# Attended sums of the sample in four groups of 32 output rows instead of one

### Which function is being tuned?

```python
def mla_attend(q_lat, q_rope, c_kv, k_rope, q_pos, k_pos):
    s = (jnp.einsum('bqhl,bkl->bhqk', q_lat, c_kv)
         + jnp.einsum('bqhr,bkr->bhqk', q_rope, k_rope)).astype(jnp.float32) * SM_SCALE
    mask = k_pos[None, :] <= q_pos[:, None]
    s = jnp.where(mask[None, None], s, -jnp.inf)
    p = jax.nn.softmax(s, axis=-1).astype(c_kv.dtype)
    return jnp.einsum('bhqk,bkl->bqhl', p, c_kv)
```

### What was edited?

The sums of each group of 32 query rows now go to that group's own 32 rows of the bank, so the bank holds 128 rows. The new tokens' product is added to the first group. A new constant, row_spread (128x128, 64 KB), gives each of the 128 rows the total of its query, VectorE divides 128 rows, and the last turn multiplies by own_query's selection matrix (128x32, four identities on top of each other) in place of the identity, which adds the four groups while it turns them.

```diff
@@ sample_stage
-        new_mask, own_query = sb("new_mask", [ROWS, SAMPLE]), sb("own_query", [P, 2, ROWS])
+        new_mask, own_query, row_spread = sb("new_mask", [ROWS, SAMPLE]), sb("own_query", [P, 2, ROWS]), sb("row_spread", [P, P])
-        inv, out_rows = sb("s_inverse", [ROWS, 1]), sb("s_out_rows", [ROWS, KV_LORA])
+        inv, out_rows = sb("s_inverse", [P, 1]), sb("s_out_rows", [P, KV_LORA])
-        out_bank, work = ps("s_out", [ROWS, KV_LORA]), ps("s_work", [P, 512])
-        spread_max, total, new_score = work[:, 0:P], work[0:ROWS, P:P + 1], work[0:ROWS, 160:160 + SAMPLE]
+        out_bank, work = ps("s_out", [P, KV_LORA]), ps("s_work", [P, 512])
+        spread_max, total, new_score = work[:, 0:P], work[:, P:P + 1], work[0:ROWS, 160:160 + SAMPLE]
...
             sp.dma_start(own_query[:], t["own_query"]).then_inc(consts, 16)
+            sp.dma_start(row_spread[:], t["row_spread"]).then_inc(consts, 16)
...
             for x in range(2 * PER):
                 for g in range(PER):
                     row = 16 * (x // PER) + 8 * (g // 2) + 2 * (x % PER) + g % 2
-                    pe.matmul(out_bank[:], probT[:, x, g * ROWS:(g + 1) * ROWS], latent_row(row), start=(x + g == 0), stop=False)
-            pe.matmul(out_bank[:], new_probT[0:SAMPLE, :], k.new_rows[:], start=False, stop=True)
-            pe.matmul(total, own_query[:, 1, :], row_total[:], start=True, stop=True).then_inc(batch_done, 1)
+                    pe.matmul(out_bank[g * ROWS:(g + 1) * ROWS, :], probT[:, x, g * ROWS:(g + 1) * ROWS], latent_row(row),
+                              start=(x == 0), stop=(x == 2 * PER - 1 and g > 0))
+            pe.matmul(out_bank[0:ROWS, :], new_probT[0:SAMPLE, :], k.new_rows[:], start=False, stop=True)
+            pe.matmul(total, row_spread[:], row_total[:], start=True, stop=True).then_inc(batch_done, 1)
             wait_free(pe, ("out",))
             pe.wait_ge(out_set, 1)
             for l in range(LC):
-                mm = pe.matmul(bank_of(("out",))[:, l * ROWS:(l + 1) * ROWS], out_rows[:, l * P:(l + 1) * P], c.ident[0:ROWS, 0:ROWS],
+                mm = pe.matmul(bank_of(("out",))[:, l * ROWS:(l + 1) * ROWS], out_rows[:, l * P:(l + 1) * P], own_query[:, 1, :],
                                start=True, stop=True)
...
             dve.memset(rope_both[:], 0.0).then_inc(zeroed, 1)
-            dve.wait_ge(consts, 32)
+            dve.wait_ge(consts, 48)
...
@@ _constants
+        "row_spread": np.tile(query, (1, P // (HEADS * DEC_SEQ))),
```

### What does the profiler show before the change?

The page is one execution under the profiler, slowest core; times in us unless marked ns, Lnnn a source line. Parts: engine busy times, 40 slices in busy tenths (PEclk is TensorE's granted clock), DMA queues, the critical chain, the costliest instruction groups (busy, mean ns, idle before and its releaser), DMA issues. The chain is left out here.

```text
span 1524.0 us, 21375 instructions; the slowest of 8 cores (1502.2 to 1524.0 us)
## 1 busy us (share of the span) xinstructions
PE 1443.0 (95%) x9018; PEld 1379.9 (91%) x9018; DVE 643.2 (42%) x965; ACT 377.3 (25%) x599; POOL 403.2 (26%) x218
## 2 busy tenths in 40 slices
PE   7899999999889999999999999999998888888998
PEld 6899998899789999999999999999997775548998
DVE  6797977308644132231313223231427554213112
ACT  6244315233440202112020211112023232311001
POOL 0489843413230303121131302122043310000000
PEclk9899988789999999999999999999999999999999
DMA  6102210510210202020120202011120048009780
GB/s 200 43 28 32 77 49 1 159 63 1 70 43 28 71 27 70 22 62 29 56 64 21 83 15 70 28 56 43 42 69 15 0 151 283 3 12 320 272 308 16
DMA packets 80549, 114.31 MB, mean 75 GB/s; under 512 B 9092, under 2 KB 67208, under 8 KB 75464
## 3 DMA queue, kind: packets, MB, share of 16 engines
q1 hardware_dynamic: 80024, 107.71, 23.5%
q0 software_dynamic: 432, 5.24, 1.1%
HBM read 110.95 MB, written 1.99 MB: 74 GB/s over the span
## 5 line engine op out<-in xcount | busy, mean ns | idle before, releaser
L324 POOL TENSOR_TENSOR w_lo<-w_raw,w_hi 128x1024 fp32r<-128x1024 f32 x80 | 195.2, 2442 | 606.9 <-ACT w_hi L319 606.9
L63 PE MATMUL gate_bank<-operand_hi,w_hi 128*128 128x344 f32 (+1 forms) x560 | 180.9, 323 | 13.7 <-DVE summed L1558 4.2
L64 PE MATMUL gate_bank<-operand_lo,w_hi 128*128 128x344 f32 (+1 forms) x560 | 180.8, 323 | 0.0
L65 PE MATMUL gate_bank<-operand_hi,w_lo 128*128 128x344 f32 (+1 forms) x560 | 180.4, 322 | 0.0
L63 PE MATMUL up_bank<-operand_hi,w_hi 128*128 128x344 f32 (+1 forms) x536 | 171.6, 320 | 2.3 <-DVE operand_lo L251 2.3
L64 PE MATMUL up_bank<-operand_lo,w_hi 128*128 128x344 f32 (+1 forms) x536 | 171.3, 320 | 0.0
L65 PE MATMUL up_bank<-operand_hi,w_lo 128*128 128x344 f32 (+1 forms) x536 | 170.9, 319 | 0.0
L1498 DVE TENSOR_TENSOR summed<-summed,down_bank 128x344 f32<-128x344 f32 (+1 forms) x224 | 114.4, 511 | 96.3 <-PE down_bank L65 96.3
L63 PE MATMUL proj<-operand_hi,w_hi 128*128 128x344 f32 (+1 forms) x432 | 145.1, 336 | 5.1 <-POOL w_lo L324 2.6
L64 PE MATMUL proj<-operand_lo,w_hi 128*128 128x344 f32 (+1 forms) x432 | 143.8, 333 | 0.0
L65 PE MATMUL proj<-operand_hi,w_lo 128*128 128x344 f32 (+1 forms) x432 | 143.6, 332 | 0.0
(11 more groups left out here) (346 smaller groups left out, 2978.1 us busy)
## 6 DMA issues: line engine op xcount, KB each, us to landing
w_raw<-in_conv_blocks SPq DMA_DIRECT2D x27, 512.0 KB, 6.0
w_raw<-in_w_ffn_gate SPq DMA_DIRECT2D x22, 512.0 KB, 5.0
w_raw<-in_w_ffn_up SPq DMA_DIRECT2D x22, 512.0 KB, 4.8
w_raw<-in_w_ffn_down SPq DMA_DIRECT2D x22, 512.0 KB, 3.5
w_gate<-in_own_gate_tiled SPq DMA_DIRECT2D x11, 1024.0 KB, 6.9
w_up<-in_own_up_tiled SPq DMA_DIRECT2D x11, 1024.0 KB, 9.4
w_down<-in_own_down_tiled SPq DMA_DIRECT2D x11, 1024.0 KB, 11.5
summed<-in_w_o_tiled SPq DMA_DIRECT2D x1, 4096.0 KB, 31.3
```

The costliest lines, as they stand in the source:

```text
L63: pe.matmul(out, w_hi(k), x_hi(k), start=(k == 0), stop=False)
L64: pe.matmul(out, w_hi(k), x_lo(k), start=False, stop=False)
L65: mm = pe.matmul(out, w_lo(k), x_hi(k), start=False, stop=(k == chunks - 1))
L324: pool.tensor_tensor(self.c.w_lo[s][:], self.c.raw[r][:], self.c.w_hi[s][:].bitcast(F32), ALU.subtract).then_inc(self.lo_set, 1)
```

### What were the times without the change?

| what | before |
|---|---|
| device time, median of 3 (lowest to highest) | 1517.44 us (1514.67 to 1538.67) |
| profiled execution: span of the slowest core | 1524.0 us |
| spans of the 8 cores | 1502.2 to 1524.0 us |
| TensorE matmul busy | 1443.0 us (95%) |
| TensorE weight load busy (overlaps matmul) | 1379.9 us (91%) |
| VectorE / ScalarE / GpSimd busy | 643.2 / 377.3 / 403.2 us |

### What was predicted before the run?

TensorE alone was taken to set the time in the sample's attention; -10.3 (sums) + 0.5 (load) + 0.1 (eviction, selection matrix) + 1 (clock) = about -8.7 us, 1517.4 to 1508.7 us, 8 times in 10 between 1503 and 1517 us.

### What happened to the run time?

Run time went down by 0.54%.

The changed kernel takes 1508.33 us (median of 4 executions, 1507.86 to 1508.51) against 1517.91 us before (median of 4, 1514.67 to 1538.67). In some executions one die has a lower granted clock and the time is longer, and the ratios here are of executions without that. The ratio is 0.9946, 95% interval 0.9928 to 0.9963: 8.2 us less (5.6 to 10.9 us), where the two medians are 9.6 us apart. It is a real gain of half a per cent.

What follows compares the result with a forecast made beforehand.

Steps and rivals of the forecast that it cites:

- That the sums bind, and nothing hides them: Sample's attention: TensorE alone sets the time, 64 records back to back for 15.31 us while the other engines wait.
- Four groups at a time, from the scores' two at a time: Sums in the sample's attention: 16 steps, 3.5 us at the higher clock, about 4.7 us starting slow; removes 10 to 10.5 us.
- The 64 KB load at the stage's start: New constant lands behind own_query, for which VectorE waits before emptying the first banks, and TensorE waits in turn: about 0.5 us.
- The wider division and the selection matrix: Behind the sums: the wider eviction and the selection matrix in the last turn cost nothing visible, some 0.1 us.
- A lower clock behind the sums: Next stage's 32 matmuls, 3.84 us before: a shorter busy stretch may leave the clock low for part; 1 us allowed.
- The total: Whole kernel: -10.3 + 0.5 + 0.1 + 1 = about -8.7 us, from 1517.4 to 1508.7 us.
- The rival, that groups changing at every matmul would not overlap: Sums: no overlap, and each of 32 matmuls shows 0.18 us of weight load, 5.8 us; about 1523 us, no separate chance.

### Why was the prediction right, and which term was off?

The main cause of the 8.2 us is that products into different groups of 32 output rows run side by side in TensorE, four at a time, if they come in turn. At 2.4 GHz the 64 records would need 15.24 x 0.91 = 13.9 us with one group, 8.90 x 0.78 = 6.9 us with two, 4.86 x 0.73 = 3.5 us with four, and 3.59 us were measured outright when matmuls that nothing uses filled TensorE's idle time in the softmax and the clock stayed up. Two runs close the other ways: with the products taking turns at four separate sums on the same 32 rows the stretch stayed at 13.9 us at that clock and the time at 1.0007 of that before, and with the four row groups kept but their products in blocks of eight it was 11.4 us and the time 1.0006. Neither several sums nor several row groups are enough by themselves.

The Trainium skill's page "TensorEngine Tiling (Array Packing)" says, under Key Properties, that different tiles of the array can load weights and multiply in parallel, and under Theoretical Speedup that a small dimension of at most 32 can bring up to 4 times. The trace agrees: 13.9 us against 3.59 us is 3.9 times.

- **That the sums bind, and nothing hides them.** Right. They took 15.4 us before and 5.8 us after in the mean of the cores, and the stage ended that much sooner.
- **Four groups at a time, from the scores' two at a time: -10 to -10.5 us.** The mechanism was right and the size nearly: -9.6 us in the mean. The prediction let six of 16 steps, four records each, run at the lower clock, 4.7 us. On five cores it was about nine, 5.4 to 5.5 us, and on three nearly all, 6.3 to 6.5 us. A step costs 0.21 us more at the lower clock, as a single record did before, but the stretch now has only 16 of them, so the low clock that TensorE brings from its idle time in the softmax weighs on a far larger share of it. Without the clock the saving is 13.9 - 3.5 = 10.4 us; the clock took back 0.8 us of that. (By the prediction's own figures, 15.31 - 4.7, a core that starts slow saves 10.6 us; its sum went by 10.3 us.)
- **The 64 KB load at the stage's start: +0.5 us.** This is the term that was mis-sized most. It measured +1.5 us in the mean (up to 2.9 us on one core over the 33.5 us usual before). VectorE's first wait ends with the last of the loads, and it ended 0.5 to 1.7 us later than the 3.82 us of before, 1.1 us in the mean. The other 0.4 us is a clock that stayed low longer behind that wait on three cores: the same 139 records took 26.3 us there at a granted clock of 0.86, and 25.1 us at 0.90 on core 1. Moving that wait to the place of use brought the way to the sums back from 34.8 to 33.3 us; adding load and wait alone to the kernel before cost 0.7 us, all of it wait.
- **The wider division and the selection matrix: +0.1 us.** Nearly: the tail grew by 0.2 us, of it 0.01 us the division (0.47 to 0.48 us) and most of the rest the small product of 128 weights in place of 32 (0.38 us in place of 0.22 us).
- **A lower clock behind the sums: +1 us.** It measured +0.6 us: three cores took 5.9 to 6.0 us for the next 32 matmuls and their copy in place of 4.4 us. That a shorter busy stretch is what lowers it is not shown, and two runs speak against it. In the kernel before with only the load and its wait added, the sums were long and five cores had the low clock behind them, just the five whose sums took 16.7 to 16.8 us and not 15.3 to 15.7 us. In the changed kernel with the wait moved, sums of 4.9 to 5.5 us were followed by it on none. In the changed kernel too it came on just the three cores whose sums ran almost wholly at the lower clock. What chooses the cores stays open.
- **The total.** -9.6 + 1.5 + 0.2 + 0.6, and 0.2 us more in the rest, make about -7.2 us in the traces; the timed executions say -8.2 us (5.6 to 10.9), and -8.7 us was forecast. That the time of 1508.7 us was met to 0.4 us (1508.33 us) is partly luck: the terms read from the traces miss by 0.7 us on the sums and 1.0 us on the load, both against the change, and 0.4 us the other way on the clock behind.
- **The rival, that groups changing at every matmul would not overlap and show their weight loads, 1523 us.** It did not happen: four weight loads together take 0.22 to 0.23 us, while matmuls run.

### What carries over to other kernels?

Where a product has at most 32 output rows and a long sum, give its parts to the four groups of 32 rows in turn, product by product, and add the groups up in a later matmul that is there anyway: at the same clock the stretch becomes nearly four times shorter (here 15.4 us became 5.8 us, as more of it ran at the lower clock), but only if the groups alternate in the program. Put the wait for a new constant where the constant is used, since one more load on a wait at a stage's start took back 1.5 of 9.6 us. After such a cut the stretch is short enough for the clock at its start to decide its length, so read the granted clock of that stretch first, core by core.

### What did the runs show of the hardware that was not expected?

The side-by-side running is not bound to the program's order. In the changed kernel, as before, the last score products stand in the program as four matmuls of the last pair of groups (two for each group, so four records each) and then three small ones for the new tokens, on the first 32 rows; L2019 are two of these. The trace on core 2 has them start in another order:

```profile
1329.53 0.63 PE L2015 MATMUL s_score<-s_scratch,q_lat_sample 128*32 128x512 f32 x2
...
1329.56 0.29 PE L2019 MATMUL s_work<-latent,q_lat_sample 128*32 128x4 f32 x4
...
1329.98 1.46 PE L2015 MATMUL s_score<-s_scratch,q_lat_sample 128*32 128x512 f32 x6
```

The small products of L2019 start 0.43 us ahead of the last six records of L2015, which come before them in the program; on all cores of all kernels here it is the same, to 0.01 us. The Trainium skill's page "TensorE: Matmul & The Clock Gate" says in Part 3 that matmuls start and end in program order; these starts differ from that, and here the measurement decides. The early starts also explain how blocks of four records of one group already ran two at a time. How far ahead the engine reaches can only be estimated: here the small products passed six waiting records, three of each of two groups, and where the products stood in blocks of 16 records for each group, a new group's first record started together with the fourth last of the old one, ahead of three that waited. Both fit a reach past three waiting records of a group; no run here varies it.

The clock moved more than the sums' own work explains: the same 64 records on the same 32 rows took 15.2 to 15.7 us before at granted clocks of 0.91 to 0.88. They took up to 16.8 us at 0.83 on five cores both with only their banks changed and with the sums untouched and only a load and its wait added at the stage's start. And filling 4.4 us of idle time, with which the sums ran at 1.00, went along with a low stretch behind them on seven of eight cores (0.72 on core 2), where the kernel with the wait moved and nothing filled had it on none.
